# A hybrid attention/SSD encoder layer: the order of the decay work in the loop over head pairs

## The chip, the cores and the metric

The kernel runs on 1 core of one Trainium2 chip. The metric is the device time of one execution in microseconds (us), the median of several runs. Of one execution there is a profile: per engine and instruction its start, its length and what ended the idle time before it.

## The reference, cut to what matters

One encoder layer is applied to two sequences, 256 and 512 tokens, in fp32: layer norm, one input projection, then an attention group and an SSD (Mamba-2) group side by side, output projection, layer norm, and a mixture of 16 experts. The change touches the SSD scan inside the chunk, which the kernel does in one loop with the attention:

```python
a_cum = jnp.cumsum(a, axis=-1)
seg = a_cum[..., :, None] - a_cum[..., None, :]
decay_in = jnp.exp(jnp.where(lower, seg, -jnp.inf))
cb = jnp.einsum("bclgn,bcsgn->bgcls", cc, bc)
y_diag = jnp.einsum("bgcls,bgrcls,bcsgrp->bclgrp", cb, decay_in, x)
```

It is done forward and backward (two directions `d`), for 6 chunks of 128 tokens and 2 groups of 4 heads. The forward direction keeps the lower triangle, the backward one the upper; both triangles hold the diagonal. Attention has 8 query heads on 2 key/value heads, 128 queries at a time.

## The kernel before, in words

All five engines have their instruction order written out by hand; they meet through semaphores alone. Everything that the change touches lies in one loop, `for p in range(NPAIR + 2)`, that stands in the program of PE, ACT and DVE (POOL has `for n in range(NG)` instead). There are NPAIR = 24 head pairs: 6 token tiles of 128 queries, 4 pairs each (two query heads that use different key heads). Pairs 0 to 7 belong to the sequence of 256 tokens, pairs 8 to 23 to that of 512. Beside two pairs runs one SSD unit `n` (NG = 12: token tile and group), so unit `n` goes with pairs 2n and 2n + 1, and one token tile, called a round below, is four pairs and two units.

Attention, pair `p`: `scores(p)` on PE; `row_max(p)` (L1279) on DVE from PSUM; `probabilities` (L914, two exponentials) on ACT; `turn` (L1740, transposes) on PE one step later; `pt_out` (L923, copies) on ACT; `pv` (L1753) on PE two steps later. After the four pairs of a tile: `inverse_sums` (L1284, reciprocal) on DVE, `inverse_rows` (L1765) on PE, `inverse_rows_out` (L930) on ACT, and `att_out` (L1289) on DVE.

SSD, unit `n`: SP loads the cumulative sums of 8 (direction, head) rows broadcast to all partitions into one of two buffers `decs` (L532), as soon as POOL has finished unit n - 2. `exponents(n, d)` (L1297) on DVE makes from each of the 4 heads of a direction `min(row + column, mask)`, 128x128 each, with `allowed` as mask: +1e4 inside the triangle, -1e4 outside. `decays(n)` (L935) on ACT takes the exponential of all 128x1024. `decayed(n)` on POOL adds the two directions (L670) and multiplies by the product C·B (`cbs`, L671), 128x512 each. `y(n)` (L1790) on PE multiplies by the tokens. Beside this, `before(n)` (L1779, PE) and `carried(n)` (L1311, DVE) make the part that the carried state gives; `ssd_sums(n)` (L680, L683, POOL) adds it to the skip term; `y_out(n)` (L1321, DVE) adds `y(n)`; `gate(n)` (L692, POOL) multiplies by the gate; `squares(n)` (L942, ACT) and from pair 21 on `group_norm` (L1336, DVE) normalise. `carried(n + 1)` waits for `ssd_sums(n)` (semaphore `s_t`), and `y_out(n)` too.

After the loop `mix_turn` (L1806) and `out_proj` (L1849 to L1851) follow on PE.

Of the kernel before, what the change touches and what calls it, by code (L numbers as in the profile page):

```python
# [20 lines left out]
ALU = mybir.AluOpType  # L21
# [7 lines left out]
P = 128  # L29
# [5 lines left out]
GROUPS, HPG = 2, 4  # L35
# [30 lines left out]
def hymba_layer(nc, A, consts, out_prompt, out_sample):  # L66
# [19 lines left out]
    with ctx:  # L86
# [3 lines left out]
        def sem(name):  # L90
            return ctx.enter_context(nc.semaphore(name))
# [8 lines left out]
        def over(name, base, skip, shape):  # L100
# [45 lines left out]
        tri = cst[:, P:3 * P].rearrange("p (d l) -> p d l", d=2)  # L146
# [16 lines left out]
        decs = [s1[:, 2048:3072].rearrange("p (d h l) -> p d h l", d=2, h=HPG),  # L163
                late[:, NT * 512:NT * 512 + 1024].rearrange("p (d h l) -> p d h l", d=2, h=HPG)]
        cbs = late[:, NT * 768:NT * 768 + NT * GROUPS * P].rearrange("p (n l) -> p n l", l=P)
        inv_rows = qksq[:, 0:512]
        cum_out = qksq[0:NT * 16, 512:640]
        msums = [m.rearrange("p (h l) -> p h l", h=HPG)
                 for m in (s1[:, 3072:3584], late[:, NT * 512 + 1024:NT * 512 + 1536])]
        offm = s1[:, 3584:4096].rearrange("p (d c) -> p d c", d=2)  # L170
        xrows = late[:, KC * PADW:KC * PADW + 4 * CW]
# [12 lines left out]
        def probT(u):  # L184
            return prob_turned[u // 4 % 2][:, u % 4]

        allowed = xrows[:, 2048:2304].rearrange("p (d l) -> p d l", d=2)
        yadd = xrows[:, 2304:2560]
        ysum = xrows[:, 2560:2816]
        ysq = xrows[:, 2816:3072]  # L190
# [91 lines left out]
        s_decl = [sem(f"s_decl{i}") for i in range(2)]  # L282
        s_cbc = sem("s_cbc")
        s_dsc = sem("s_dsc")
        s_rcp = sem("s_rcp")
        s_rb = sem("s_rb")
        s_rbc = sem("s_rbc")
# [19 lines left out]
        s_m = sem("s_m")  # L307
# [80 lines left out]
        NPAIR = NU // 2  # L388
# [47 lines left out]
        LDT, CSUB = ANEG, W2  # L436

        def d16(r):
            return dtw[:, r, :].rearrange("p (t c) -> p t c", t=NT)
# [177 lines left out]
        def _(pool):  # L617
            ch = Chain(pool, s_pool)
# [45 lines left out]

            def decayed(n):
                pool.wait_ge(s_edec, n + 1)
                if n >= 2:
                    pool.wait_ge(s_y, n - 1)
                dec, m = decs[n % 2], msums[n % 2]
                ch.link(nc.gpsimd.tensor_tensor(m, dec[:, 0], dec[:, 1], ALU.add))  # L670
                nc.gpsimd.tensor_tensor(m, m, cbs[:, n, :].unsqueeze(1).broadcast_to([P, HPG, P]),  # L671
                                        ALU.mult).then_inc(s_m, 1)

            def ssd_sums(n):
                t, g = ssd_units[n]
# [16 lines left out]
                nc.gpsimd.tensor_tensor(z, ysum, z, ALU.mult).then_inc(s_yz, 1)  # L692

            pool.wait_ge(s_param, 16 * 9)
            pool.wait_ge(s_cbc, 3)
            for n in range(NG):
                if n:
                    gate(n - 1)
                ssd_sums(n)
                decayed(n)  # L700
            gate(NG - 1)

            for t in range(NT):
# [68 lines left out]
        def _(act):  # L772
# [176 lines left out]
            for p in range(NPAIR + 1):  # L949
                if p < NPAIR:  # L950
                    probabilities(2 * p)
                    probabilities(2 * p + 1)
                if p:
                    pt_out(2 * p - 2)
                    pt_out(2 * p - 1)
                if p % 4 == 0 and p:
                    inverse_rows_out(p // 4 - 1)
                if p % 2:
                    decays(p // 2)
                if p % 2 == 0 and p >= 4:  # L960
                    squares(p // 2 - 2)
                if p == 2 * EARLY + 4:
                    group_root(0, EARLY)
# [131 lines left out]
        def _(dve):  # L1095
# [195 lines left out]
            def exponents(n, d):  # L1291
                t, g = ssd_units[n]
                dve.wait_ge(s_decl[n % 2], 16 * (n // 2 + 1))
                for h in range(HPG):
                    c = d * NH + g * HPG + h
                    v = decs[n % 2][:, d, h]
                    last = nc.vector.scalar_tensor_tensor(v, v, d16(CSUB)[:, t, c:c + 1], allowed[:, d, :],  # L1297
                                                          ALU.add, ALU.min)
                if d:
                    last.then_inc(s_dsc, 1)  # L1300

            def carried(n):
                t, g = ssd_units[n]
# [55 lines left out]

            dve.wait_ge(s_ldt, 1)  # L1360
            dve.wait_ge(s_cbc, 3)
            ch.link(nc.vector.tensor_scalar(allowed, tri, 2e4, -1e4, ALU.mult, ALU.add))
            for p in range(NPAIR + 2):
                if p < NPAIR:
                    row_max(p)
                if p % 4 == 0 and p:
                    inverse_sums(p // 4 - 1)
                if p % 2 == 0 and p < NPAIR:
                    carried(p // 2)
                if p % 2 and p >= 3:  # L1370
                    y_out(p // 2 - 1)
                if p < NPAIR:
                    exponents(p // 2, p % 2)
                if p % 4 == 1 and p >= 5:
                    att_out((p - 5) // 4)
                if p == 2 * EARLY + 3:
                    group_var(0, EARLY)
                if p >= 2 * EARLY + 5:
                    if p == 2 * EARLY + 5:
                        group_scale(0, EARLY)  # L1380
                    for n in range(2 * (p - 2 * EARLY - 5), min(EARLY, 2 * (p - 2 * EARLY - 4))):
                        group_norm(n)
# [166 lines left out]
        def _(pe):  # L1549
# [183 lines left out]
            def turn(u):  # L1733
                n = seq_of[att_units[u][0]][1]
                pe.wait_ge(s_exp, u + 1)
                k = turn_slot(u)
                if k >= 2:
                    pe.wait_ge(*slot_free(k))
                for b in range(n):
                    last = nc.tensor.transpose(ps[:, 4 + k % 2, b * P:(b + 1) * P], prob[:, u % 4, b * P:(b + 1) * P],  # L1740
                                               ident)
                last.then_inc(s_pt, 1)

            def pv(p):
                t, _, j = att_units[2 * p]
                a, n = seq_of[t]
                pe.wait_ge(s_pts, 2 * p + 2)
                if j == 0 and t:
                    pe.wait_ge(s_ao, t)
                for b in range(n):  # L1750
                    for i in range(NKV):
                        rows = slice(i * HD, (i + 1) * HD)
                        last = nc.tensor.matmul(ps[rows, 7, j * P:(j + 1) * P],  # L1753
                                                kvd[:, a + b, P + i * HD:P + (i + 1) * HD],
                                                probT(2 * p + i)[:, b, :], start=(b == 0), stop=(b == n - 1))
                last.then_inc(s_pv, 1)
# [54 lines left out]
            for p in range(NPAIR + 2):  # L1811
                if p < NPAIR:
                    scores(p)
                if p % 2 == 0 and p < NPAIR:
                    before(p // 2)
                if p % 2 and p >= 3:
                    y(p // 2 - 1)
                if 1 <= p <= NPAIR:
                    turn(2 * p - 2)
                    turn(2 * p - 1)  # L1820
                if p % 4 == 0 and p:
                    inverse_rows(p // 4 - 1)
                if p >= 2:
                    pv(p - 2)
            mix_turn(0)
            mix_turn(1)

# [261 lines left out]
```

## Time and profile before

| what | value |
|---|---|
| median of 3 runs | 1115.85 us (1112.58 to 1119.95) |
| the profiled execution, its own time | 1114.85 us |
| its span, first to last instruction | 1113.0 us |
| the loop, first scores to `mix_turn` | 244.2 to 360.6 us |
| mean granted TensorE clock | 0.965 |

Times in rows are microseconds from the span's start. In a timeline a row is `start, length, engine, line, operation, output<-inputs, shape xcount`, and in brackets the engine's idle time before it and what ended it; neighbouring instructions of one line are one row. The profile is of one execution, 1.0 us below the median of the runs.

### The profile page before, as it was taken

What the parts mean: (1) busy time and instruction counts of PE and PEld (TensorE: products, weight loads), DVE (VectorE), ACT (ScalarE), POOL (GpSimd) and SP (SyncE); (2) the same over time, 40 slices, a digit from 0 to 9 for tenths busy, and PEclk for the clock granted to TensorE, in tenths of its full rate; (3) what the DMA queues carried; (4) which work ended last, traced back from release to release, by engine and by line L of the source; (5) the groups of instructions that cost most, each with busy time, mean ns of one, the idle gap of its engine ahead of it and who ended that gap; (6) DMA issues with size and microseconds to landing.
All of it is one profiled execution on the core that took longest, in us unless ns stands there. A gap on an engine that the chain in (4) does not pass through costs nothing.

```text
span 1113.0 us, 18620 instructions
## 1 busy us (share of the span) xinstructions
PE 1011.7 (91%) x7906; PEld 551.3 (50%) x7906; DVE 419.8 (38%) x667; ACT 260.1 (23%) x483; POOL 235.1 (21%) x283
## 2 busy tenths in 40 slices
PE   5999976968888899999999999999999999999980
PEld 2568765756676678766633333333333333333330
DVE  5426778167897676693111010111001011101017
ACT  1143334335676522310111110011110011110004
POOL 0004997115554000001101011111011111011110
PEclk9999989986998899999999999999999999999995
DMA  9101200041114501405399999999999999999966
GB/s 329 43 5 72 76 1 2 1 113 57 58 58 133 218 38 57 180 33 200 120 416 387 387 403 387 387 386 407 389 397 391 387 387 400 393 390 398 403 230 236
DMA packets 64186, 260.31 MB, mean 234 GB/s; under 512 B 7336, under 2 KB 11400, under 8 KB 47759
## 3 DMA queue, kind: packets, MB, share of 16 engines
q1 hardware_dynamic: 55918, 240.83, 55.7%
q0 software_dynamic: 8224, 18.88, 6.6%
q8 instruction: 31, 0.51, 0.2%
q14 instruction: 13, 0.10, 0.0%
HBM read 243.91 MB, written 15.78 MB: 233 GB/s over the span
## 4 chain that ended last, share of the span: by engine, by line
PE 70%; DVE 11%; DMA 7%; POOL 6%; ACT 3%; issue 3%; SPq 0%; ACTq 0%; DVEq 0%; POOLq 0%
PE ps L2000 27%; PE ps L2009 12%; DMA ring<-in_w_e_up 5%; PE ps L1621 4%; PE ps L1893 2%; PE ps L1877 2%; PE ps L1615 2%; PE ps L1878 2%; PE ps L1879 2%; PE ps L1849 2%; PE ps L1850 2%; PE ps L1851 2%; DVE late L1176 2%; DVE late L1297 1%; PE ps L1978 1%
## 5 line engine op out<-in xcount | busy, mean ns | idle before, releaser
L2000 PE MATMUL ps<-ring,mix 128*32 128x512 f32 x1536 | 170.7, 592 | 0.8 <-DMA ring<-in_w_e_up 0.8
L2000 PE MATMUL ps<-late,mix 128*32 128x512 f32 x1536 | 171.0, 593 | 0.0
L1502 DVE TENSOR_TENSOR mix<-mix,ps 128x768 f32<-128x768 f32 x16 | 15.3, 955 | 328.3 <-ACT mix L1059 328.3
L1059 ACT ACTIVATE mix<-ps 128x768 f32<-128x768 f32 x16 | 13.0, 810 | 464.2 <-PE ps L2000 464.2
L2000 PEld LDWEIGHTS ps<-ring,mix 128*32 128x32 f32 x1536 | 49.7, 110 | 116.3 <-issue 113.1
L2000 PEld LDWEIGHTS ps<-late,mix 128*32 128x32 f32 x1536 | 48.2, 110 | 108.3 <-issue 107.6
L2009 PE MATMUL ps<-late,mix 128*32 128x256 f32 (+1 forms) x1024 | 86.0, 487 | 1.3 <-issue 1.3
L2009 PE MATMUL ps<-ring,mix 128*32 128x256 f32 (+1 forms) x1024 | 85.7, 486 | 0.9 <-DMA ring<-in_w_e_down 0.9
L1509 DVE TENSOR_SCALAR mix<-ps,att 128x256 f32<-128x256 f32 (+1 forms) x30 | 17.1, 613 | 143.0 <-PE ps L2009 143.0
L2009 PEld LDWEIGHTS ps<-ring,mix 128*32 128x32 f32 x1024 | 33.1, 110 | 50.1 <-issue 37.9
L2009 PEld LDWEIGHTS ps<-late,mix 128*32 128x32 f32 x1024 | 31.9, 110 | 43.7 <-issue 31.5
L732 POOL DMA_INDIRECT acc_rows<-mix,idx_now x30 | 46.7, 1558 | 15.0 <-POOL idx_now L740 10.5
L737 POOL COPY idx_now<-idxT 96x1 int32 (+1 forms) x14 | 2.5, 180 | 219.4 <-PE ps L1978 213.0
L1595 PE MATMUL ps<-xl,wh 128*128 128x512 f32 (+1 forms) x128 | 45.1, 352 | 0.0
L1621 PE MATMUL ps<-ring,xT 128*128 128x512 f32 x96 | 43.9, 611 | 1.2 <-ACT xT L781 1.2
L740 POOL COPY idx_now<-idx 128x2 int32 (+1 forms) x16 | 3.0, 185 | 191.2 <-DVE mix L1509 187.0
L1877 PE MATMUL ps<-ring_r,xT_r 128*128 128x512 f32 x96 | 40.5, 422 | 0.0
L1176 DVE SCALAR_TENSOR_TENSOR late<-late,cw 128x770 f32<-128x770 f32 x32 | 39.1, 1226 | 0.8
L1878 PE MATMUL ps<-late_r,xT_r 128*128 128x512 f32 x96 | 37.5, 390 | 0.0
L1879 PE MATMUL ps<-ring_r,mix_r 128*128 128x512 f32 x96 | 37.4, 390 | 0.0
L914 ACT ACTIVATE ring<-ps,att 128x512 f32<-128x512 f32 (+1 forms) x48 | 29.1, 612 | 23.7 <-DVE att L1279 23.4
L781 ACT ACTIVATE late<-ps 128x512 f32<-128x512 f32 (+1 forms) x55 | 25.5, 513 | 30.1 <-PE ps L1596 23.6
(312 smaller groups left out, 1703.4 us busy)
## 6 DMA issues: line engine op xcount, KB each, us to landing
late<-in_w_e_gate SPq DMA_DIRECT2D x32, 1024.0 KB, 17.2
late<-in_w_e_up SPq DMA_DIRECT2D x32, 1024.0 KB, 19.1
ring<-in_w_e_gate SPq DMA_DIRECT2D x32, 1024.0 KB, 17.1
ring<-in_w_e_up SPq DMA_DIRECT2D x32, 1024.0 KB, 20.1
late<-in_w_e_down SPq DMA_DIRECT2D x16, 2048.0 KB, 21.9
ring<-in_w_e_down SPq DMA_DIRECT2D x16, 2048.0 KB, 21.8
ring<-in_w_in SPq DMA_DIRECT2D x3, 2048.0 KB, 8.9
late<-in_w_ple_gate SPq DMA_DIRECT2D x2, 2048.0 KB, 13.1
```

Of the source, the lines that this page charges most:

```text
L732: pool.indirect_dma_start(acc_parts[i], bass.IndirectOffsetOnAxis(ap=idx_now[:, 1 + i:2 + i], axis=0), ye[i], None, compute_op=ALU.add).th ...
L781: return nc.scalar.activation(o, i, ACT.Copy)
L914: nc.scalar.activation(prob[:, u % 4, 0:L], ps[:, score_bank(u // 2) + i, 0:L], ACT.Exp, bias=att[:, 0, u:u + 1], accum_out=att[:, 1, u:u ...
L1176: ins = nc.vector.scalar_tensor_tensor(conv[:, m, :], u_pad[:, m, j:j + CW], cw[:, m, j:j + 1], conv[:, m, :], ALU.mult, ALU.add)
L1595: nc.tensor.matmul(o, w_h, xl[:, k, a * P:(a + w) * P], start=False, stop=False)
L1615: last = nc.tensor.matmul(bank[:, 0:272], lhs[k], wkv[:, k, :], start=(k == 0), stop=(k == KD - 1))
L1621: last = nc.tensor.matmul(bank, lhs[k], slotk[0][:, k, :], start=(k == 0), stop=(k == KD - 1))
L1877: nc.tensor.matmul(o, x_h, wpg_h[h][:, k, :], start=(k == 0), stop=False)
L1878: nc.tensor.matmul(o, x_h, wpg_l[h][:, k, :], start=False, stop=False)
L1879: last = nc.tensor.matmul(o, x_l, wpg_h[h][:, k, :], start=False, stop=False)
L2000: last = nc.tensor.matmul(ps[32 * j:32 * (j + 1), GU + g, :].rearrange("p (w c) -> p w c", w=2), xeT[:, k, 32 * g:32 * (g + 1)], gu_w[q][: ...
L2009: last = nc.tensor.matmul(ps[32 * j:32 * (j + 1), DN + i, 0:cols], src[:, k, 32 * g:32 * (g + 1)], w[:, cols * c:cols * (c + 1)], start=(k ...
```

## The change

The mask leaves the exponents: DVE now takes `min(row + column, log dt)` with two per-partition scalars (`tensor_scalar` in place of `scalar_tensor_tensor`), one call of `exponents` earlier in the loop, and `exponents(0, 0)` ahead of it. DVE makes for each unit a masked C·B for both directions (`cbT`, 128x256), and POOL multiplies both directions by it (128x1024) before it adds them (128x512). `decays(n)` moves on ACT from the odd to the even pair. POOL does `decayed(n)` ahead of `gate(n - 1)` and `ssd_sums(n)`. PE does `inverse_rows` behind `pv`. One setup instruction (128x256) goes.

```diff
-        allowed = xrows[:, 2048:2304].rearrange("p (d l) -> p d l", d=2)
+        cbT = xrows[:, 2048:2304].rearrange("p (d l) -> p d l", d=2)
...
             def decayed(n):
                 pool.wait_ge(s_edec, n + 1)
+                pool.wait_ge(s_cbs, n + 1)
+                dec, m = decs[n % 2], msums[n % 2]
+                nc.gpsimd.tensor_tensor(dec, dec, cbT.unsqueeze(2).broadcast_to([P, 2, HPG, P]),
+                                        ALU.mult).then_inc(s_masked, 1)
+                pool.wait_ge(s_masked, n + 1)
                 if n >= 2:
                     pool.wait_ge(s_y, n - 1)
-                dec, m = decs[n % 2], msums[n % 2]
-                ch.link(nc.gpsimd.tensor_tensor(m, dec[:, 0], dec[:, 1], ALU.add))
-                nc.gpsimd.tensor_tensor(m, m, cbs[:, n, :].unsqueeze(1).broadcast_to([P, HPG, P]),
-                                        ALU.mult).then_inc(s_m, 1)
+                nc.gpsimd.tensor_tensor(m, dec[:, 0], dec[:, 1], ALU.add).then_inc(s_m, 1)
...
-            pool.wait_ge(s_cbc, 3)
             for n in range(NG):
+                decayed(n)
                 if n:
                     gate(n - 1)
                 ssd_sums(n)
-                decayed(n)
...
-                if p % 2:
+                if p % 2 == 0 and p < NPAIR:
                     decays(p // 2)
...
-                    last = nc.vector.scalar_tensor_tensor(v, v, d16(CSUB)[:, t, c:c + 1], allowed[:, d, :],
-                                                          ALU.add, ALU.min)
+                    last = nc.vector.tensor_scalar(v, v, d16(CSUB)[:, t, c:c + 1], d16(LDT)[:, t, c:c + 1],
+                                                   ALU.add, ALU.min)
                 if d:
                     last.then_inc(s_dsc, 1)
+                    if n:
+                        dve.wait_ge(s_masked, n)
+                    nc.vector.tensor_tensor(cbT, cbs[:, n, :].unsqueeze(1).broadcast_to([P, 2, P]), tri,
+                                            ALU.mult).then_inc(s_cbs, 1)
...
-            ch.link(nc.vector.tensor_scalar(allowed, tri, 2e4, -1e4, ALU.mult, ALU.add))
+            exponents(0, 0)
...
-                if p < NPAIR:
-                    exponents(p // 2, p % 2)
+                if p + 1 < NPAIR:
+                    exponents((p + 1) // 2, (p + 1) % 2)
...
+                if p >= 2:
+                    pv(p - 2)
                 if p % 4 == 0 and p:
                     inverse_rows(p // 4 - 1)
-                if p >= 2:
-                    pv(p - 2)
```

On POOL, before, a unit of the longer sequence (unit 6, then the start of unit 7) stands like this: `gate(5)` (L692), `ssd_sums(6)` (L680, L683), `decayed(6)` (L670, L671).

```order
L692 TENSOR_TENSOR mix<-late,mix 128x256 [waits s_yo]
L680 TENSOR_TENSOR late<-late,hpar 128x256 [waits s_offm,s_yo]
L683 TENSOR_TENSOR late<-late,ring 128x256 [waits s_pool] x2
L670 TENSOR_TENSOR ring<-ring 128x512 [waits s_y,s_edec]
L671 TENSOR_TENSOR ring<-ring,late 128x512 [waits s_pool]
```

In the changed program the same unit is `decayed(6)` (L671, L676), `gate(5)` (L696), `ssd_sums(6)` (L684, L687); the row behind it is the start of unit 7.

```order
L671 TENSOR_TENSOR ring<-ring,late 128x1024 [waits s_cbs,s_edec]
L676 TENSOR_TENSOR ring<-ring 128x512 [waits s_y,s_masked]
L696 TENSOR_TENSOR mix<-late,mix 128x256 [waits s_yo]
L684 TENSOR_TENSOR late<-late,hpar 128x256 [waits s_offm,s_yo]
L687 TENSOR_TENSOR late<-late,ring 128x256 [waits s_pool] x2
L671 TENSOR_TENSOR late<-late 128x1024 [waits s_cbs,s_edec]
```

So the wait for ACT's exponentials (`s_edec`) moved ahead of the gate and of the sums, and the first instruction behind it is twice as long in elements.

On DVE, before, pairs 13 and 14 stand like this, from the row maximum of pair 13 on (`ring` and `late` are the two buffers `decs`, here of units 6 and 7).

```order
L1279 TENSOR_REDUCE att<-ps 128x2 [waits s_sc]
L1321 TENSOR_TENSOR late<-late,ps 128x256 [waits s_yz,s_t,s_y]
L1297 SCALAR_TENSOR_TENSOR ring<-ring,dtw,late 128x128 [waits s_decl0]
L1297 SCALAR_TENSOR_TENSOR ring<-ring,dtw,late 128x128 x3
L1289 TENSOR_TENSOR mix<-ps,qksq 128x512 [waits s_rbc,s_pv]
L1279 TENSOR_REDUCE att<-ps 128x2 [waits s_sc]
L1311 TENSOR_TENSOR ring<-ps,dtw 128x256 [waits s_t,s_off]
```

In the changed program the same stretch holds the exponents of the next unit, and pair 14 closes the exponents of its unit and the masked product (L1306).

```order
L1328 TENSOR_TENSOR late<-late,ps 128x256 [waits s_yz,s_t,s_y]
L1300 TENSOR_SCALAR late<-late,dtw 128x128 [waits s_decl1]
L1300 TENSOR_SCALAR late<-late,dtw 128x128 x3
L1292 TENSOR_TENSOR mix<-ps,qksq 128x512 [waits s_rbc,s_pv]
L1282 TENSOR_REDUCE att<-ps 128x2 [waits s_sc]
L1318 TENSOR_TENSOR ring<-ps,dtw 128x256 [waits s_t,s_off]
L1318 TENSOR_TENSOR ring<-ps,dtw 128x256
L1300 TENSOR_SCALAR late<-late,dtw 128x128 [waits s_decl1]
L1300 TENSOR_SCALAR late<-late,dtw 128x128 x3
L1306 TENSOR_TENSOR late<-late,cst 128x256 [waits s_masked]
```

So the last exponents that ACT waits for stand directly behind `carried` (L1318), which waits for POOL's sums of the unit before (`s_t`).

## Rows read from the trace of the kernel before

**Rows 1.** Window: us; PE, PEld, DVE, ACT, POOL busy (x count); clock, DMA, GB/s.

```profile
296.00:316.00 20.00, 17.21 (x168) 13.57 (x166) 18.27 (x33) 14.57 (x35) 11.62 (x13) 1.00 0.15 54
```

**Rows 2.** Timeline of DVE: row maxima of pairs 8, 12, 20, 22.

```profile
277.52 1.23 DVE L1279 TENSOR_REDUCE att<-ps 128x2 f32<-128x1024 f32 x1 [0.67 <-PE ps L1728]
...
295.40 1.21 DVE L1279 TENSOR_REDUCE att<-ps 128x2 f32<-128x1024 f32 x1
...
332.57 1.21 DVE L1279 TENSOR_REDUCE att<-ps 128x2 f32<-128x1024 f32 x1
...
347.06 1.21 DVE L1279 TENSOR_REDUCE att<-ps 128x2 f32<-128x1024 f32 x1
```

**Rows 3.** Timeline: exponents on DVE beside POOL, and four of them with POOL idle.

```profile
284.61 2.53 DVE L1297 SCALAR_TENSOR_TENSOR ring<-ring,dtw,late 128x128 f32<-128x128 f32 x4
284.77 0.77 POOL L692 TENSOR_TENSOR mix<-late,mix 128x256 f32<-128x256 f32 x1 [4.14 <-DVE late L1321]
...
285.50 0.66 POOL L680 TENSOR_TENSOR late<-late,hpar 128x256 f32<-128x256 f32 x1
...
286.24 0.75 POOL L683 TENSOR_TENSOR late<-late,ring 128x256 f32<-128x256 f32 x1
...
287.06 0.68 DVE L1289 TENSOR_TENSOR mix<-ps,qksq 128x512 f32<-128x512 f32 x1
...
289.66 1.26 POOL L671 TENSOR_TENSOR ring<-ring,late 128x512 f32<-128x512 f32 x1
...
348.52 1.13 DVE L1297 SCALAR_TENSOR_TENSOR late<-late,dtw 128x128 f32<-128x128 f32 x4
```

**Rows 4.** Timeline of DVE in a stretch that holds one exponent alone.

```profile
289.65 1.42 DVE L1297 SCALAR_TENSOR_TENSOR late<-late,dtw 128x128 f32<-128x128 f32 x1
```

**Rows 5.** Timeline: two scalar operations on DVE, POOL busy, then idle.

```profile
175.28 2.15 POOL L638 TENSOR_TENSOR mix<-mix,qkw 128x512 f32<-128x512 f32 x1
176.20 1.29 DVE L1211 TENSOR_SCALAR dtw<-dtw 128x96 f32<-128x96 f32 x1
...
244.02 0.28 DVE L1362 TENSOR_SCALAR late<-cst 128x256 f32<-128x256 f32 x1
```

**Rows 6.** Groups by line and shape: xcount | busy us, mean ns | idle before.

```profile
L1111 DVE TENSOR_SCALAR xa<-xa,mv,sd 128x1024 f32<-128x1024 f32 x12 | 9.8, 813 | 0.4
...
L683 POOL TENSOR_TENSOR late<-late,ring 128x256 f32<-128x256 f32 x16 | 11.8, 735 | 1.3
...
L671 POOL TENSOR_TENSOR late<-late 128x512 f32<-128x512 f32 x6 | 7.6, 1266 | 0.5
...
L935 ACT ACTIVATE late<-late 128x1024 f32<-128x1024 f32 x6 | 6.3, 1058 | 4.6 <-DVE late L1297 4.6
```

**Rows 7.** Timeline of DVE, ACT and PE after the row maxima of pairs 12 and 14.

```profile
296.65 0.70 DVE L1311 TENSOR_TENSOR ring<-ps,dtw 128x256 f32<-128x256 f32 x2
296.65 0.69 ACT L914 ACTIVATE ring<-ps,att 128x512 f32<-128x512 f32 x1
...
298.73 1.09 PE L1765 MATMUL ps<-cst,att 128*64 128x128 f32 x16 [1.91 <-ACT gb_in L781]
...
300.35 0.41 ACT L942 ACTIVATE late<-mix 128x256 f32<-128x256 f32 x1
300.62 0.19 PEld L1728 LDWEIGHTS ps<-kh,qh 64*128 64x128 f32 x2 [0.17 <-issue]
...
307.43 0.69 ACT L914 ACTIVATE ring<-ps,att 128x512 f32<-128x512 f32 x1 [0.68 <-DVE att L1279]
...
309.73 0.43 ACT L942 ACTIVATE late<-mix 128x256 f32<-128x256 f32 x1
```

**Rows 8.** Timeline of the loop's start and end.

```profile
245.24 0.69 DVE L1279 TENSOR_REDUCE att<-ps 128x2 f32<-128x512 f32 x1 [0.94 <-PE ps L1728]
...
335.90 1.45 PE L1765 MATMUL ps<-cst,att 128*64 128x128 f32 x16 [2.44 <-ACT gb_in L781]
...
360.56 1.09 PE L1806 MATMUL ps<-cst,mix 128*128 128x128 f32 x8
```

**Rows 9.** The window behind that idle stretch, columns as in rows 1.

```profile
336.00:340.00 4.00, 4.00 (x38) 3.48 (x37) 1.03 (x3) 2.81 (x7) 0.36 (x1) 0.57 0.38 135
```

More of the change, by code:

```diff
@@ L284, in hymba_layer @@
         s_dsc = sem("s_dsc")
+        s_cbs = sem("s_cbs")
+        s_masked = sem("s_masked")
         s_rcp = sem("s_rcp")
```

## Prediction

> **What bounds the kernel now.** I read the windows first. In a round of the longer sequence DVE is busy 18.3 of 20 us, PE 17.2, ACT 14.6, POOL 11.6 [rows 1]: DVE is the one to look at, and only in the loop; everything behind it starts from the loop's end and moves with it. The row maxima on DVE give the pace: pairs 8 and 20 are three rounds apart and start at 277.52 and 332.57 us, so a round takes 55.05 / 3 = 18.35 us [rows 2].
>
> Next the timeline of DVE beside POOL, for why DVE is so busy. Four exponents take 1.13 us where POOL is idle, and 2.5 us where it works [rows 3]. The reader is to see the lock-step in the row of 284.61: the first of the four gets through, and then the gate (284.77), the skip product (285.50) and the sum (286.24) run on POOL one behind the other, and the four end 0.15 us behind POOL's third. A single exponent that comes while a 1.26 us addition runs takes 1.42 us [rows 3, 4]. So one exponent gets in per POOL instruction: it waits until the one that runs is done. This, not its own work, makes DVE late: 16 exponents a round cost some 10 us instead of 4.5.
>
> **The change part by part.**
>
> *Exponents with two scalars.* 96 instructions change their form. Alone, a `scalar_tensor_tensor` costs 1.13 / 4 = 0.28 us [rows 3]. A `tensor_scalar` takes 0.28 us at 256 columns with constants and 0.81 us at 1024 with two per-partition scalars [rows 5, 6]; at 128 columns I put it between 0.2 and 0.35 us and take 0.28: no gain, at most 96 x 0.08 = 8 us of DVE time. What matters is whether it still waits for POOL, since it reads one tensor and no longer two. The one clear row says yes: 96 columns took 1.29 us and ended at 177.49, when POOL's instruction (175.28 + 2.15 = 177.43) had ended [rows 5]. I take it that it waits; the other answer is a rival below.
>
> The Trainium skill ("SBUF — State Buffer", section "Who interferes with whom") has both halves of this: a DVE instruction with one SBUF input stays out of GpSimd's way, except in a 2-port mode, which `tensor_scalar` can enter and in which the later of the two waits for the whole instruction. By the exception the sum stands as it is here; by the first half alone it would be the rival "no waiting", 1115 us. The row of 176.20 sides with the exception.
>
> *POOL's product over both directions.* Per unit an addition and a product of 1.27 us each become a product over 128x1024 and an addition. 256 columns take 0.735 us and 512 take 1.266 [rows 6], 0.53 more per 256, so 1024 take 1.27 + 2 x 0.53 = 2.33 us. Bounds: 2 x 1.27 = 2.53 above; 1.27 + 0.53 = 1.80 below, if the second half streamed twice as fast. POOL gets 1.06 us more per unit, 12 units.
>
> *Order.* POOL now waits for ACT's exponentials before the gate and the sums. Since `carried(n + 1)` on DVE waits for the sums of unit n, a ring closes that did not exist: sums, `carried`, exponents, `decays` on ACT, product, addition, gate, sums. And the exponents that come behind `y_out` meet POOL in its longest stretch: four of them need four POOL instructions to pass. I work out a round from time 0, where ACT starts the probabilities of the round's first pair, just behind its row maximum.
>
> First unit. ACT has probabilities, copies and the inverse rows, and the place behind them came 300.35 - 296.65 = 3.70 us after the start [rows 7]; there `decays` now stands. It takes 1.06 [rows 6], POOL follows 0.08 later (its gap between 286.16 and 286.24 [rows 3]): product 4.84 to 7.17, addition to 8.52, gate (0.77) to 9.37, skip product (0.66) to 10.0. On DVE the exponents for the next unit come behind the second pair's row maximum, whose scores wait on PE for the inverse rows: at 300.62 before, one `pv` of 1 us earlier now, so 3.0 to 3.9, row maximum to 5.1, `y_out` (half of the 0.70 us of two such operations [rows 7]) to 5.45. That is inside the product. The four get in at 7.17, 8.52, 9.37 and 10.0, the last is done at 10.1. Then `att_out` (0.6 of its 0.68 [rows 3]) and the third pair's row maximum (1.21 [rows 2]): 11.9.
>
> Second unit. Here `decays` stands 309.73 - 307.43 = 2.30 us behind the probabilities' start [rows 7]: 14.25 to 15.3, then product 15.39 to 17.72, addition to 19.07, gate to 19.9, skip product to 20.5. DVE has `carried` 0.70, four exponents 1.13 (POOL is idle [rows 3]), the masked product 0.3 (an estimate from the same shape [rows 7]), a row maximum 1.21, `y_out` 0.35, less what neighbours overlap, and comes to the moved exponents at 15.5, a tenth behind the product's start. Fourth exponent 20.6, row maximum of the next round 21.85. Should the first exponent slip in ahead of the product, the fourth stands behind the gate: 21.15. I take 21.5 us a round against 18.35: **+3.15, and three rounds +9.4 us**. The sums end at 11.5 and 22.0, so they hold up nothing much: `carried` is due at 12 and 22.
>
> *First eight pairs* (245.24 to 277.52 before [rows 2, 8], 32.3 us). Same scheme, with half-length exponentials and copies. `exponents(0, 0)` ahead of the loop lets POOL start unit 0 at 249.0; product, addition, skip product and sum hold the four exponents of unit 1 until 254.1, and pair 2's row maximum ends at 254.9 only; two more half rounds of 9 and 11 us and one of 8 give pair 4 at 263.0, pair 6 at 273.9, pair 8 at 281.9 to 282.6: **+4.7**.
>
> *Pairs 20 to 22.* Before 347.06 - 332.57 = 14.5 us [rows 2]; now 11.9 and two group norms and a reciprocal behind the exponents, 1.1 (an estimate from the 0.70 us of two operations of that width [rows 7]): **-1.5**.
>
> *Tail.* From pair 22's row maximum to `mix_turn` it was 360.56 - 347.06 = 13.5 us [rows 2, 8]. Now `decays(11)` comes one pair earlier: row maximum 1.2, `decays` at 3.5, POOL 4.6 to 9.8, while the norms in front of the last reciprocal wait behind product and addition until 8.8; inverse rows to 10, `y(11)`, `pv` to 12.0: **-1.5**.
>
> *Inverse rows behind the values.* They filled a 1.91 us wait for a copy on ACT [rows 7]; now `pv` (1 us) stands in it. PE gains 1 us a round, which it then waits longer elsewhere: hidden, as PE is not late.
>
> *Clock.* After the 2.44 us idle stretch before pair 21 the granted clock was 0.57 on average, near its level of 1.2 GHz, over the next 4 us, and the inverse rows took 1.45 instead of 1.09 us [rows 7 to 9]. In the new order PE has nothing from about 15.6 to 19.9 of each round. I add 0.36 x 3 rounds: **+1**.
>
> *Rest.* `cbT` (12 on DVE, 0.3 us) stands behind the last exponent that ACT waits for, under 1.06 us of `decays`: nothing. The loads of the sums start when POOL has added; they have a unit's time: nothing.
>
> Sum: 4.7 + 9.4 - 1.5 - 1.5 + 1 = +12 us. On the profiled execution 1114.85 + 12 = 1126.9; it lies 1.0 below the median, so 1127 is, if anything, low. I forecast **1127 us**. With the product at 1.80 or 2.53 us the sum moves by up to 10 x 0.53 = 5 down, 2 up; with the slips and the clock, 1119 to 1134 for this case alone.
>
> **Rivals.**
>
> *No waiting:* the new form does not wait for POOL (one input). For it: it reads one tensor. Against: the row of 176.20. Then the ring decides: `carried` 0.70, exponents 1.13, `decays` 1.06, POOL 2.33 + 1.27 + 0.77 + 0.66 + 1.5, hops 0.2, 9.6 us a unit, 19.2 a round: +0.85 x 3 = +2.6, the first pairs even, the end -4. **1114 to 1116 us.**
>
> *As meant:* the earlier decays free PE. PE is busy 17.2 of 20 us [rows 1], 15.8 a round; if rounds fell to 16.5, three give -5.5, pairs 20 to 22 (8.2 instead of 14.5) -6, the tail -4: **1100 us**. It needs POOL's part of the ring under 5.5 us, with a product near 1 us, which 1.27 us for half the elements speaks against; or an order of events that I don't see.
>
> *PE falls to its lower clock:* the 4 us without work in each round cost not one slow stretch behind it but most of the next. PE's 15.8 us a round, half of it at half speed, become some 24 us and PE sets the pace: +5.5 x 3 and some +8 before and after, **1140 us**. For it: one idle stretch did slow what followed. It decides once PE's slow stretch reaches past the third pair's scores. Against: that stretch cost some 4 us of slow clock and no more [rows 9].
>
> **How the numbers follow.** This forecast 0.53 (two thirds of it slower by over 1%, 11 us, about what a measurement of this kernel can tell from no change; the rest within), no waiting 0.2 (within 1%), as meant 0.17 (faster), lower clock 0.1 (slower). Slower 0.36 + 0.1 = 0.46; same 0.17 + 0.2 = 0.37; faster 0.17. The range takes in the bounds of the sum and most of two rivals: 1104 to 1139; the likeliest case alone has 1119 to 1134.
>
> **What would show it.** Right: rounds of 21 to 22 us between the row maxima of pairs 8, 12, 16, 20; the product near 2.3 us; exponents after `y_out` that end 0.1 us behind POOL instructions, one each, with a mean near 1 us, those after `carried` near 0.28; PE idle for 4 us before the inverse rows. Wrong: exponents under 0.4 us beside a busy POOL (no waiting); rounds below 18 us; a clock of 0.5 through whole rounds; or `carried` waiting for the sums by more than half a microsecond.

## The result, and the profile after

The changed kernel takes **1128.86 us** (median of 4 runs, 1127.12 to 1129.99). The kernel before took 1114.53 us beside it (median of 4, 1112.58 to 1119.95). The ratio is 1.0119, with a 95% interval of 1.0094 to 1.0145: slower, by 0.9 to 1.5%. The forecast was 1127.0 us in a range of 1104 to 1139. The profiled execution has a span of 1128.2 us at a mean granted clock of 0.951 (before: 1113.0 us, 0.965).

The pace first: the timeline of DVE in the changed kernel, row maxima of pairs 0, 8, 12, 16, 20 and 22, which answer to [rows 2, 8].

```profile
247.47 0.69 DVE L1282 TENSOR_REDUCE att<-ps 128x2 f32<-128x512 f32 x1
...
282.55 1.21 DVE L1282 TENSOR_REDUCE att<-ps 128x2 f32<-128x1024 f32 x1
...
304.78 1.21 DVE L1282 TENSOR_REDUCE att<-ps 128x2 f32<-128x1024 f32 x1
...
326.53 1.21 DVE L1282 TENSOR_REDUCE att<-ps 128x2 f32<-128x1024 f32 x1
...
349.62 1.21 DVE L1282 TENSOR_REDUCE att<-ps 128x2 f32<-128x1024 f32 x1
...
363.69 1.22 DVE L1282 TENSOR_REDUCE att<-ps 128x2 f32<-128x1024 f32 x1
```

And the timeline of PE at the loop's end: `mix_turn`, which began at 360.56 us before [rows 8].

```profile
375.68 1.09 PE L1813 MATMUL ps<-cst,mix 128*128 128x128 f32 x8
```

The three rounds between 282.55 and 349.62 take 22.36 us each; they took 18.35. By sections of the loop, each worked out from these rows and [rows 2, 8]:

| section, us | before | after | moved | forecast |
|---|---|---|---|---|
| row maximum of pair 0 to that of pair 8 | 32.3 | 35.1 | +2.8 | +4.7 |
| pair 8 to pair 20, three rounds | 55.05 | 67.07 | +12.0 | +9.4, and +1 for the clock |
| pair 20 to pair 22 | 14.5 | 14.1 | -0.4 | -1.5 |
| pair 22 to `mix_turn` | 13.5 | 12.0 | -1.5 | -1.5 |
| the loop | 115.3 | 128.2 | +12.9 | +12 |

What stands behind `mix_turn` takes the same in both, 752.4 and 752.5 us (1113.0 - 360.6 and 1128.2 - 375.7). The first row maximum begins 2.2 us later (247.47 against 245.24). That is not put down to the change: over the ten kernels below it lies between 244.6 and 247.6, and the fastest of them, with none of the change's edits ahead of the loop, has 247.4.

The windows of the changed kernel: the stretch of [rows 1], then four around the inverse rows behind pairs 8, 12, 16 and 20 (compare [rows 9]), then the three rounds; columns as there.

```profile
296.00:316.00 20.00, 17.15 (x156) 13.27 (x155) 15.87 (x27) 12.86 (x31) 9.81 (x8) 0.91 0.08 29
...
286.00:290.00 4.00, 4.00 (x26) 2.92 (x23) 0.72 (x1) 1.94 (x4) 0.70 (x1) 0.50 0.02 4
308.00:312.00 4.00, 3.90 (x26) 2.89 (x27) 0.39 (x2) 2.33 (x5) 0.27 (x1) 0.57 0.00 0
330.00:334.00 4.00, 4.00 (x25) 2.92 (x26) 1.43 (x5) 2.13 (x5) 0.52 (x1) 0.50 0.02 4
352.00:356.00 4.00, 3.05 (x22) 2.43 (x22) 1.03 (x4) 2.33 (x6) 0.00 (x0) 0.55 0.00 0
...
282.55:304.78 22.23, 19.12 (x146) 15.02 (x148) 17.27 (x30) 12.65 (x31) 11.79 (x11) 0.77 0.15 51
304.78:326.53 21.75, 18.68 (x170) 14.34 (x166) 18.14 (x32) 12.87 (x31) 11.52 (x11) 0.92 0.13 47
326.53:349.62 23.09, 19.87 (x157) 15.75 (x157) 17.68 (x32) 13.19 (x31) 13.23 (x13) 0.78 0.15 49
```

The same three rounds of the kernel before, cut at its row maxima:

```profile
277.52:295.40 17.88, 15.19 (x139) 11.63 (x140) 16.04 (x26) 12.13 (x31) 9.33 (x10) 0.97 0.18 60
295.40:313.95 18.55, 16.40 (x162) 12.99 (x161) 16.82 (x29) 13.19 (x31) 10.09 (x11) 1.00 0.16 58
313.95:332.57 18.62, 16.47 (x163) 13.02 (x162) 16.89 (x30) 13.19 (x31) 10.88 (x13) 1.00 0.19 58
```

DVE, which was busy nine tenths of a round, is busy eight tenths of the longer one, and no engine fills it. The granted clock is 0.50 to 0.57 in the four windows around inverse rows, near the level of 1.2 GHz; between 280 and 348 us the kernel before had one such stretch [rows 9]. Over whole rounds it is 0.77, 0.92 and 0.78, where it was 0.97 and twice 1.00, and PE is busy 57.7 us in the three rounds instead of 48.1. The engines wait for each other in turn. The groups of waits of the changed kernel from 282 to 350 us show it; columns: us in total, times, longest.

```profile
DVE att L1282 <- PE ps L1735: 11.2, 7, 3.6
...
POOL ring L671 <- ACT ring L938: 16.3, 3, 6.2
...
PE ps L1772 <- ACT gb_in L784: 10.8, 3, 4.7
```

The sources of the changed kernel, which answer to [rows 6] (count, then min/median/max in ns): the exponents, POOL's product and addition, and the inverse rows.

```profile
L1300 DVE TENSOR_SCALAR ring<-ring,dtw x48: 333/342/2398, 246.3 to 352.4; 128x128 f32<-128x128 f32 x48
L671 POOL TENSOR_TENSOR ring<-ring,late x6: 2346/2353/2432, 251.3 to 356.6; 128x1024 f32<-128x1024 f32 x6
L676 POOL TENSOR_TENSOR ring<-ring x6: 1265/1269/1285, 253.8 to 359.0; 128x512 f32<-128x512 f32 x6
L1772 PE MATMUL ps<-cst,att x96: 272/421/476, 266.3 to 373.4; 128*64 128x128 f32 x96
```

The same instruction with two scalars takes 0.33 us or 2.40 us. The timeline of the changed kernel through the second of the three rounds shows which one when.

```profile
306.02 0.69 ACT L917 ACTIVATE ring<-ps,att 128x512 f32<-128x512 f32 x1 [3.59 <-DVE att L1282]
...
308.10 1.97 PE L1772 MATMUL ps<-cst,att 128*64 128x128 f32 x16 [2.85 <-ACT gb_in L784]
...
310.61 1.05 ACT L938 ACTIVATE ring<-ring 128x1024 f32<-128x1024 f32 x1
...
311.73 2.36 POOL L671 TENSOR_TENSOR ring<-ring,late 128x1024 f32<-128x1024 f32 x1 [6.16 <-ACT ring L938]
...
313.16 3.63 DVE L1300 TENSOR_SCALAR late<-late,dtw 128x128 f32<-128x128 f32 x4
314.17 1.28 POOL L676 TENSOR_TENSOR ring<-ring 128x512 f32<-128x512 f32 x1
...
315.40 0.74 POOL L696 TENSOR_TENSOR mix<-late,mix 128x256 f32<-128x256 f32 x1
...
316.08 0.62 POOL L684 TENSOR_TENSOR late<-late,hpar 128x256 f32<-128x256 f32 x1
316.71 0.68 DVE L1292 TENSOR_TENSOR mix<-ps,qksq 128x512 f32<-128x512 f32 x1
...
317.31 1.21 DVE L1282 TENSOR_REDUCE att<-ps 128x2 f32<-128x1024 f32 x1
...
319.10 1.10 DVE L1300 TENSOR_SCALAR late<-late,dtw 128x128 f32<-128x128 f32 x4
```

Four exponents that come at 313.16, inside the product, take 3.63 us and end at 316.79, which is 0.09 us after the fourth POOL instruction (316.08 + 0.62 = 316.70). Only then `att_out` and the third pair's row maximum follow. Four that come at 319.10, when POOL is idle, take 1.10 us.

At the start of the third round `carried` waits for POOL's sums, in the timeline of DVE:

```profile
328.80 0.76 DVE L1318 TENSOR_TENSOR ring<-ps,dtw 128x256 f32<-128x256 f32 x2 [0.95 <-POOL late L687]
```

### The profile page after: what moved, and what is told of

Read it like the earlier page. It is cut to its first block, busy times and chain, and to the rows that moved or that the text cites. A ratio compares the mean times of both kernels' runs of the same rounds, so it can differ in the third digit from the quotient of the medians.

```text
span 1128.2 us, 18641 instructions
## 1 busy us (share of the span) xinstructions
PE 1026.5 (91%) x7906; PEld 561.0 (50%) x7906; DVE 428.3 (38%) x678; ACT 259.0 (23%) x483; POOL 246.7 (22%) x283
## 4 chain that ended last, share of the span: by engine, by line
PE 74%; DVE 11%; POOL 5%; DMA 4%; ACT 3%; issue 2%; SPq 0%; ACTq 0%; POOLq 0%; DVEq 0%
PE ps L2007 28%; PE ps L2016 13%; PE ps L1628 4%; DMA ring<-in_w_e_up 2%; DVE ring L1300 2%; PE ps L1900 2%; PE ps L1884 2%; PE ps L1622 2%; PE ps L1885 2%; PE ps L1886 2%; PE ps L1856 2%; PE ps L1857 2%; PE ps L1858 2%; DVE late L1179 1%; PE ps L1985 1%
## 6 DMA issues: line engine op xcount, KB each, us to landing
late<-in_w_e_up SPq DMA_DIRECT2D x32, 1024.0 KB, 19.2
```

## The experiments

The first batch set theory A, the prediction's own (POOL's product is longer, and the exponents moved behind `y_out` wait through it, one per POOL instruction), against rivals. The kernels of each batch ran beside the kernel before on the same chip: it took 1115.85 us in the first batch (12 runs), 1115.86 in the second (12), 1116.05 in the third (19). Rounds are read from the one profiled execution of a kernel.

**POOL's old order in the changed kernel.**

```diff
             for n in range(NG):
-                decayed(n)
                 if n:
                     gate(n - 1)
                 ssd_sums(n)
+                decayed(n)
```

> The changed kernel with POOL's old order (gate, sums, then decayed). Theory A (POOL's order closes a ring through DVE and ACT, and the product with the addition behind it holds the moved exponents one per POOL instruction): the moved exponents now meet gate and sums only, rounds fall from 22.4 to 18 to 18.5 us and the time to 1112 to 1118 us. Rival B (the 1.06 us that the product is longer per unit is what costs, wherever it stands): order makes no difference, 1125 to 1130 us. Rival C (PE at its lower clock sets the pace): rounds stay above 21 us, 1125 us or more.

1132.6 us, ratio 1.0142 (1.0113 to 1.0171), rounds 23.57 us. **A missed: this order is not better.** The groups of waits from 282 to 350 us and the timeline of this kernel say why.

```profile
POOL mix L696 <- DVE late L1328: 34.3, 6, 9.6
...
DVE ring L1300 <- DMA ring<-cum_rows: 3.2, 3, 1.5
```

```profile
322.57 0.73 POOL L696 TENSOR_TENSOR mix<-late,mix 128x256 f32<-128x256 f32 x1 [2.73 <-DVE late L1328]
...
323.39 4.49 DVE L1300 TENSOR_SCALAR ring<-ring,dtw 128x128 f32<-128x128 f32 x4 [0.91 <-DMA ring<-cum_rows]
...
325.45 2.35 POOL L671 TENSOR_TENSOR late<-late 128x1024 f32<-128x1024 f32 x1
```

In the old order POOL's run begins with the gate, and the gate waits for `y_out`, the very instruction that the moved exponents stand behind. So both start together and the exponents meet the product either way: 4.49 us for four. On top, the product stands later, so the loads of the next sums do too, and DVE waits for them three times. What the exponents meet is fixed by their own new place, not by POOL's order.

**The arithmetic of before in the new orders.** The mask is back in the exponents; POOL adds first and multiplies 128x512; no masked C·B.

```diff
-    nc.gpsimd.tensor_tensor(dec, dec, cbT.unsqueeze(2).broadcast_to([P, 2, HPG, P]), ALU.mult)
-    nc.gpsimd.tensor_tensor(m, dec[:, 0], dec[:, 1], ALU.add)
+    nc.gpsimd.tensor_tensor(m, dec[:, 0], dec[:, 1], ALU.add)
+    nc.gpsimd.tensor_tensor(m, m, cbs[:, n, :].unsqueeze(1).broadcast_to([P, HPG, P]), ALU.mult)
...
-    nc.vector.tensor_scalar(v, v, d16(CSUB)[:, t, c:c + 1], d16(LDT)[:, t, c:c + 1], ALU.add, ALU.min)
+    nc.vector.scalar_tensor_tensor(v, v, d16(CSUB)[:, t, c:c + 1], allowed[:, d, :], ALU.add, ALU.min)
```

> The changed kernel with the arithmetic of before (mask in the exponents, addition first, product over 128x512, no masked C.B), in the new order of all engines. Theory A: the product stands on the path of both half rounds, so each loses 1.06 us: rounds near 20.2 us, 1116 to 1119 us. Rival B (order irrelevant, the product's length is all): back to before, 1112 to 1116 us. Rival D (POOL's length is not on the path): 1127 to 1130 us.

1109.34 us, ratio 0.9936 (0.9915 to 0.9957), rounds 19.14 us: 6.5 us faster than before and 19.5 faster than the changed kernel. A had the direction and too small a size. Taken together the new orders are no loss; the arithmetic is. The rounds themselves are longer than the 18.35 us of before; in the profiled execution the gain stands outside them (pairs 0 to 8 in 29.95 us instead of 32.3, pairs 20 to 22 in 13.0 instead of 14.5, from there to `mix_turn` 12.0 instead of 13.5).

**The form of the exponents alone.** The changed kernel with the mask back in the exponents, in a tile of its own; the long product stays.

```diff
-    nc.vector.tensor_scalar(v, v, d16(CSUB)[:, t, c:c + 1], d16(LDT)[:, t, c:c + 1], ALU.add, ALU.min)
+    nc.vector.scalar_tensor_tensor(v, v, d16(CSUB)[:, t, c:c + 1], allowed[:, d, :], ALU.add, ALU.min)
```

> The changed kernel with the old form of the exponents (scalar_tensor_tensor with a mask tensor in SBUF, in a tile of its own) and everything else new. Theory A (both forms wait for POOL alike and cost about the same alone): 1126 to 1132 us. Rival F (the form with two scalars is cheaper, or waits less): slower than the changed kernel by 3 us or more, above 1132 us.

1125.68 us, ratio 1.0082 (1.005 to 1.0113), rounds 22.06 us: a little below A's figures, and the rival by which the form with two scalars is the cheaper one falls. The source of these exponents in this kernel, beside the row of L1300 above:

```profile
L1301 DVE SCALAR_TENSOR_TENSOR ring<-ring,dtw,allowed x48: 334/346/2457, 244.1 to 349.3; 128x128 f32<-128x128 f32 x48
```

0.33 us at the least and 2.46 at the most, as with two scalars: both forms cost the same and both wait for POOL. (Of the 3 us between the profiled executions of this kernel and of the changed one, 2.3 stand ahead of the loop: the first row maximum begins at 245.19 instead of 247.47.) Between this kernel and the one above it (1125.68 - 1109.34 = 16.3 us) lies POOL's part: the long product ahead of the addition, with the masked C·B that it needs, and nothing else.

**The values ahead of the inverse rows, alone, in the kernel before.**

```diff
-                if p % 4 == 0 and p:
-                    inverse_rows(p // 4 - 1)
                 if p >= 2:
                     pv(p - 2)
+                if p % 4 == 0 and p:
+                    inverse_rows(p // 4 - 1)
```

> The kernel before with one part of the change alone: the inverse rows behind the values on PE. Before, DVE stands idle 1.7 us a round for the scores that come behind inverse rows and values. Theory A: there the scores come 1 us earlier and DVE, which sets the pace, gains 0.7 to 1 us in each of 5 rounds: 1109 to 1112 us. Rival E (PE is not late, the gain is waited away, as the prediction said of the changed kernel): 1113 to 1116 us.

1109.85 us, ratio 0.994 (0.9919 to 0.996), rounds 17.62 us: A right. The timeline of this kernel, around pair 12:

```profile
295.51 1.09 PE L1753 MATMUL ps<-gb_in,kvd 128*64 128x128 f32 x16
...
297.52 1.09 PE L1765 MATMUL ps<-cst,att 128*64 128x128 f32 x16 [0.91 <-ACT gb_in L781]
```

The 1.91 us in which PE waited for a copy [rows 7] became 0.91 with the values in it. The new orders together (1109.34) gain no more than this one edit (1109.85).

**The same edit undone in the changed kernel** (the diff above, backwards).

> The changed kernel with the inverse rows ahead of the values again on PE. Theory A (in the changed order DVE is held behind the product in any case, so PE's 1 us a round is waited away): 1127 to 1132 us. Rival H (what was gained in the kernel before, some 6 us, is gained here too): 1133 to 1137 us.

1129.41 us, ratio 1.012 (1.0086 to 1.0154), against 1128.86 and 1.0119: A right. What is worth 6 us in the kernel before is worth nothing here. PE's inverse rows without it, in the timeline of this kernel, in the round shown above:

```profile
307.84 1.86 PE L1772 MATMUL ps<-cst,att 128*64 128x128 f32 x16 [3.49 <-ACT gb_in L784]
```

Counted from the row maximum of pair 12 (304.51 here, 304.78 in the changed kernel) they begin at the same place, 3.3 us behind it: the wait for ACT's copy grew from 2.85 to 3.49 us and ends where it ended. The values now stand between them and the next scores, so the row maximum of pair 13 comes 7.87 instead of 6.91 us behind that of pair 12. Over the three rounds nothing of this is left (22.38 against 22.36 us a round); where it is won back was not separated, and the profiled execution of this kernel took 1133.79 us, 4.4 above the median of its runs.

**The arithmetic alone, in the old orders.** The kernel before with two scalars, masked C·B and the product over both directions; every place and order as before.

```diff
-    nc.gpsimd.tensor_tensor(m, dec[:, 0], dec[:, 1], ALU.add)
-    nc.gpsimd.tensor_tensor(m, m, cbs[:, n, :].unsqueeze(1).broadcast_to([P, HPG, P]), ALU.mult)
+    nc.gpsimd.tensor_tensor(dec, dec, cbT.unsqueeze(2).broadcast_to([P, 2, HPG, P]), ALU.mult)
+    nc.gpsimd.tensor_tensor(m, dec[:, 0], dec[:, 1], ALU.add)
...
-    nc.vector.scalar_tensor_tensor(v, v, d16(CSUB)[:, t, c:c + 1], allowed[:, d, :], ALU.add, ALU.min)
+    nc.vector.tensor_scalar(v, v, d16(CSUB)[:, t, c:c + 1], d16(LDT)[:, t, c:c + 1], ALU.add, ALU.min)
```

> The kernel before with the new arithmetic alone: two scalars, masked C.B, the product over both directions first; every place and order as before. Theory A (DVE sets the pace and waits for each POOL instruction it meets, the product of 2.35 us included): each unit costs 1.06 to 1.6 us more, 1127 to 1134 us. Rival I (in the old order the longer product stands in slack, only the new order makes it dear): 1114 to 1118 us.

1125.49 us, ratio 1.0084 (1.0051 to 1.0118), rounds 20.47 us: A nearly right, the rival by which the arithmetic is hidden in the old orders wrong. The timeline of this kernel:

```profile
293.65 2.36 POOL L671 TENSOR_TENSOR ring<-ring,late 128x1024 f32<-128x1024 f32 x1 [1.26 <-ACT ring L939]
...
294.80 3.15 DVE L1301 TENSOR_SCALAR late<-late,dtw 128x128 f32<-128x128 f32 x4
```

The four arithmetic and order corners are then, in us of time and of a round:

| | orders of before | new orders |
|---|---|---|
| arithmetic of before | 1114.5 to 1116.1, 18.35 | 1109.3, 19.14 |
| new arithmetic | 1125.5, 20.47 | 1128.9, 22.36 |

The new arithmetic costs some 10 us in the old orders and 19.5 in the new. (The round of 19.14 is from an execution of 1112.65, 3.3 us above the median of its runs.)

**Both halves of the exponents where POOL is idle.** The changed kernel, with a unit's eight exponents behind `carried(n)`.

```diff
-            exponents(0, 0)
             for p in range(NPAIR + 2):
...
-                if p + 1 < NPAIR:
-                    exponents((p + 1) // 2, (p + 1) % 2)
+                if p % 2 == 0 and p < NPAIR:
+                    exponents(p // 2, 0)
+                    exponents(p // 2, 1)
```

> The changed kernel with both halves of the exponents directly behind the carried part of their own unit, where POOL stands idle until the decays come; nothing else undone. Theory A (the moved exponents are held one per POOL instruction, product and addition above all): four exponents that took 4.4 us take 1.1, the ring through DVE grows by 1.06 us a unit but had slack in every first unit: rounds from 22.4 to 20 to 21 us, 1117 to 1123 us. Rival G (POOL's own chain of sums, carried, exponents, decays, product is the limit, waiting or not): the chain is 1.06 us longer per unit, 1130 us or more.

1121.49 us, ratio 1.0055 (1.0038 to 1.0072), rounds 20.45 us: A right. Source of the exponents, then the groups of waits from 282 to 350 us:

```profile
L1300 DVE TENSOR_SCALAR ring<-ring,dtw x48: 336/341/347, 247.8 to 348.7; 128x128 f32<-128x128 f32 x48
L1300 DVE TENSOR_SCALAR late<-late,dtw x48: 336/341/349, 256.7 to 358.5; 128x128 f32<-128x128 f32 x48
```

```profile
DVE ring L1318 <- POOL late L687: 24.3, 7, 4.3
```

Not one of the 96 waits: none takes over 0.35 us, and 7.4 us of the loss are gone. What is left is the ring, now bare: `carried` waits 24.3 us for POOL's sums, which stand behind the long product.

**Everything good in one kernel.** The kernel before, POOL and arithmetic untouched, with the values ahead of the inverse rows, `decays(n)` at the even pair and both halves of the exponents behind `carried(n)`.

```diff
-                if p < NPAIR:
-                    exponents(p // 2, p % 2)
+                if p % 2 == 0 and p < NPAIR:
+                    exponents(p // 2, 0)
+                    exponents(p // 2, 1)
...
-                if p % 2:
+                if p % 2 == 0 and p < NPAIR:
                     decays(p // 2)
...
-                if p % 4 == 0 and p:
-                    inverse_rows(p // 4 - 1)
                 if p >= 2:
                     pv(p - 2)
+                if p % 4 == 0 and p:
+                    inverse_rows(p // 4 - 1)
```

> The kernel before with three moves: values ahead of the inverse rows, decays at the even pair, both halves of the exponents behind the carried part; POOL and the arithmetic as before. Theory A: the exponents now come where POOL has ended its run and take 0.28 us each, DVE stops setting the pace, rounds fall to 16.5 to 17.3 us (PE is busy 15.8 a round), 1101 to 1106 us, below both kernels. Rival G (POOL's chain is the limit): rounds of 18 us or more, 1110 us or more.

**1104.76 us** (1104.21 to 1107.34), ratio 0.9902 (0.987 to 0.9934): A right, and faster than both kernels. Rounds of 16.64 us. The window of [rows 1] in this kernel, and its timeline with eight exponents in a row:

```profile
296.00:316.00 20.00, 19.46 (x191) 15.26 (x192) 16.63 (x36) 14.20 (x35) 11.06 (x13) 1.00 0.18 67
```

```profile
295.03 3.20 DVE L1297 SCALAR_TENSOR_TENSOR ring<-ring,dtw,late 128x128 f32<-128x128 f32 x8
```

PE is busy 19.5 of 20 us at a granted clock of 1.00: it hardly waits in this stretch any more, and it sets the pace. The exponents are not wholly out of POOL's way: POOL's product starts at 295.22, inside these eight, which take 3.20 us where eight without a wait would take some 2.3 (twice the 1.13 us of [rows 3]).

**POOL's order, once the exponents are out of its way.** Two kernels: the one with both halves behind `carried`, with POOL's old order (the first diff of this section), and the fastest one with POOL's new order (that diff backwards). The theory, as it stood after the first batch: POOL's order made no gain at first because the exponents met POOL's run in either order; without that meeting the ring decides, and the old order is better.

> f1_both_behind_carried with POOL's old order (gate, sums, then decayed), the new arithmetic kept. Why e1_pool_order gained nothing is open. Theory A2 (both matter: the ring through the sums, and that the moved exponents meet POOL's run, which starts with the gate behind the same DVE instruction in either order): with the exponents out of the run the order counts, rounds from 20.5 to 17.5 to 18.5 us, 1107 to 1114 us. Rival J (POOL's order never mattered, only where the exponents stand): rounds stay near 20.5, 1119 to 1124 us.

1119.14 us, ratio 1.0029 (1.001 to 1.0047), rounds 18.73 instead of 20.45 us. The waits of `carried` from 282 to 350 us in this kernel:

```profile
DVE ring L1318 <- POOL late L687: 5.1, 5, 1.3
```

They fell from 24.3 to 5.1 us and the rounds by 1.7 us, nearly as the theory says (17.5 to 18.5), but the whole only by 2.4 us, inside the rival's range: pairs 20 to 22 take 14.3 us instead of 11.9. Part of the gap is the spread of executions, since the two profiled ones lie 5.1 us apart (1123.16 and 1118.06). Mixed.

> f4_old_arithmetic_idle_slots with POOL's new order (decayed ahead of gate and sums), the old arithmetic kept. Theory A2 (the ring sums, carried, eight exponents 2.2, decays 1.06, addition and product 2.6, gate and sums 2.9 closes at some 9.2 us a unit): rounds from 16.6 to 18.2 to 18.8 us, 1110 to 1115 us. Rival J (POOL's order never mattered): rounds stay near 16.6 us, 1103 to 1107 us.

1111.48 us, ratio 0.9967 (0.9952 to 0.9983), rounds 18.14 instead of 16.64 us: the theory's numbers. Its timeline shows the wait that the new order brings in, with the old arithmetic too:

```profile
297.59 0.76 DVE L1311 TENSOR_TENSOR ring<-ps,dtw 128x256 f32<-128x256 f32 x2 [3.03 <-POOL late L683]
```

## Why the prediction was right

The time (1128.9 against 1127) and the sign came out, and in the main by the steps that were given. That the loop's sum is off by under 1 us (+12.9 against +12) is in part luck: the first pairs were put 1.9 us too high, the rounds 1.6 and pairs 20 to 22 1.1 too low. The second of the three rounds, from the probabilities' start (306.02), against the working; the right column is read from the timeline shown under the result.

| step of a round, first unit | forecast | measured |
|---|---|---|
| `decays` starts on ACT | 3.70 | 4.59 |
| product on POOL | 4.84 to 7.17 | 5.71 to 8.07 |
| fourth exponent done | 10.1 | 10.77 |
| third pair's row maximum done | 11.9 | 12.50 |

- **Exponents wait for POOL, one per instruction:** right. They end 0.09 us behind POOL's fourth instruction (forecast 0.1), and the mean over 96 is 663 ns against 341 ns where POOL is idle. The row with constants that decided this [rows 5] decided it rightly; the rival "no waiting" is refuted by exponents of 2.40 us. (The row of 1.26 us that the prediction calls an addition is POOL's product, L671; both take 1.27 us, so nothing changes.) The Trainium skill ("SBUF — State Buffer", section "Who interferes with whom") lets a DVE instruction with one SBUF input pass GpSimd, except in a 2-port mode, which `tensor_scalar` can enter. The trace agrees with the exception: 0.33 us beside an idle POOL and up to 2.40 us beside a busy one; that the exponents run in such a mode no run here shows.
- **Cost of an exponent alone:** four take 1.10 us, forecast 1.13. No gain from the form, as taken.
- **Product over both directions:** 2.35 us, forecast 2.33.
- **Rounds: the mis-sized term,** +12.0 us against +9.4 and +1. Two sums of the working were too small, and both are about PE around the inverse rows. `decays` was put at 3.70 us, from a round in which the inverse rows took 1.09 us; in the second round they take 1.97, behind an idle stretch of 2.85 us, and `decays` stands at 4.59. The clock term took 0.36 us a round from one such case [rows 8]; the inverse rows alone now take 1.97 - 1.09 = 0.88 more in each of the four tiles whose windows stand above. Against 21.15 us with the slip that the working allowed for and 21.85 without it, the rounds took 22.23, 21.75 and 23.09; two of the three lie above the 21 to 22 us that were to show the forecast right. The second has the slip: at 321.92 an exponent gets in just ahead of the product (322.00), and the fourth stands behind the gate. The third has besides a wait of `carried` (0.95 us) and three waits of DVE for PE in its first unit (0.64, 0.44 and 0.22 us).
- **First eight pairs:** +2.8 instead of +4.7; the direction held. **Pairs 20 to 22:** -0.4 instead of -1.5, with inverse rows as slow in them (1.98 us, 2.94 us idle ahead of them). **Tail:** -1.5, as said.
- **Inverse rows behind the values, hidden:** right for this kernel (1129.41 without it), though the same edit alone gains 6 us. The reason given, that PE is not late, does not say why the same edit gained in the kernel before; what makes it worth nothing here is argued and not shown.
- **The ring holds up little:** right in the main as the changed kernel stands, since the exponents are later still. But one of the prediction's signs of being wrong, a wait of `carried` of more than half a microsecond, came once in the three rounds (0.95 us). With the exponents out of the way the ring is bare and takes 20.45 us a round; the rival that let the ring decide had worked out 19.2.
- **As meant (1100 us)** does not happen with this arithmetic. With the old one, and the moved exponents where POOL is idle for the most part, 1104.8 us were reached: some of the new orders were worth having (POOL's was not: 1111.5 us with it), the long product was not.
- **PE at its lower clock** came in part: not through whole rounds, but with a mean of 0.77, 0.92 and 0.78 in the three, more than the one slow stretch a round that the term took. PE stood idle for 2.85 to 4.69 us ahead of the inverse rows, where 4 us were forecast. What this cost by itself is not shown; the kernel with the inverse rows first has rounds as long, 22.38 us, at a mean clock of 0.87 over its three.

What stays open, beside the clock's share: the values ahead of the inverse rows give as much alone as all the new orders together, so what the earlier `decays` and POOL's order add or take in the new orders with the old arithmetic was not separated further.

## What to carry to other kernels

Before DVE work is moved, look at what POOL does at the new place: here the same four instructions cost 1.1 us beside an idle POOL and 2.8 to 4.7 beside a busy one (four from 291.49 and four from 321.92 in the changed kernel), and neither their form nor POOL's order changed that, only their place. Cost an exchange of work by the engine that receives it and by who waits there: a mask that vanished from DVE at no gain doubled a product on POOL and cost 10 to 20 us. And try the parts of a bundle singly: one edit of this change gained 6 us alone and nothing in company.

## What the runs showed that was not expected

- The two forms of the exponent cost the same alone (at the least 333 and 334 ns for 128x128) and wait alike beside POOL (at the most 2398 and 2457 ns), though one reads one tensor and the other two.
- Sixteen small matmuls behind a wait of PE took 1.97 us instead of 1.09 in four tiles of the changed kernel (waits of 2.85 to 4.69 us, granted clock 0.50 to 0.57 in the windows around them), over twice the excess of the one case that the forecast took (0.36 us behind 2.44 us idle). The length of that wait alone does not say which it will be: behind 3.59 us in the kernel with POOL's old order and behind 3.38 us in the one with the mask back they took 1.09 (at 331.13 and 328.07), behind 2.12 us with the new arithmetic alone 1.97 (at 284.60).
- POOL's order, which was taken for a main cause, makes nothing better as long as DVE meets POOL's run in both orders (1132.6 against 1128.9), and 1.5 to 1.7 us a round once it does not.
